# Convolution tiles spread over three engines, and seven weight units of the input projection split into two formats

### Which function is being tuned?

```python
def _layer(x, conv_prev, ...):
    h = _rmsnorm(x, g_mix)
    z = h @ w_in + b_in                    # 1024 -> 7168, fp32
    a_lin, a_gate, zb, g_a, g_b = columns of z
    glu = a_lin * sigmoid(a_gate)
    conv_in = concatenate([conv_prev, glu], axis=1)
    ya = depthwise_causal_conv(conv_in, conv_w, conv_b)      # 31 taps, 1024 channels
    ya = silu(layernorm(ya)) @ w_a_out
    u, v = split(gelu(zb));  v = layernorm(v)                # 1536 each
    yb = (u * chunk_spatial_mix(v, w_s, b_s)) @ w_b_out
    x = x + (sigmoid(g_a) * ya + sigmoid(g_b) * yb) @ w_o
    x = x + square(relu(rmsnorm(x) @ w_ff1)) @ w_ff2
    x = x + sigmoid(rmsnorm(x) @ w_ple_gate + b_ple_gate) * (p_l @ w_ple)
```

### What was edited?

Tiles 2, 5 and 6 of the convolution leave VectorE: ScalarE makes one product for each tap, in groups of 8, and GpSimd adds the groups and folds the sum. Units 12, 13 (V, tiles 24 to 27), 17, 19 (U, tiles 34, 35, 38, 39) and 21, 23, 25 (GATES, tiles 42, 43, 46, 47, 50, 51) are split, in two slots for `w_hi` and `w_lo`; the rows `h` are split once. The inputs of the mixing are loaded at the start of V and not within A, `p` at the end of V. The points at which norms, high parts and squares stand in each engine's order move by up to three tiles.

```diff
+EARLY_SPLIT = (12, 13, 17, 19, 21, 23, 25)
+EARLY_SLOTS = 2
...
-AUX_AT = {"v_mean": 32, "v_var": 36, "turn0": 42, "turn1": 42, "turn2": 43,
-          "mix0": 44, "mix1": 45, "mix2": 47, "mix3": 48, "c_mean": 49, "c_var": 54,
+AUX_AT = {"v_mean": 33, "v_var": 37, "turn0": 42, "turn1": 42, "turn2": 43,
+          "mix0": 44, "mix1": 45, "mix2": 47, "mix3": 48, "c_mean": 49, "c_var": 55,
...
+def slot_of(q):
+    return q % EARLY_SLOTS if q < N_EARLY else (q - N_EARLY + EARLY_SLOTS) % SPLIT_SLOTS
...
+EARLY_HIGH_AT = (18, 20, 28, 32, 36, 40, 44)
+B_HIGH_AT, B_LOW_AT = (49, 50, 52, 53, 57, 58), (55, 55, 55, 55, 57, 58)
...
+SIDE_TILES = (2, 5, 6)
+DVE_TILES = tuple(k for k in range(KD) if k not in SIDE_TILES)
+TAP_GROUP, PROD_ROWS = 8, 5
+SIDE_BEHIND = {4: ((0, 1), (0, 2)), 5: ((0, 3),), 7: ((1, 1),)}
+SIDE_GROUPS = -(-TAPS // TAP_GROUP)
+SIDE_SUMS = SIDE_GROUPS - 1 + 3
...
+            if j in EARLY_TILES:
+                return early_summed, EARLY_TILES.index(j) + 1
...
+                    pe.wait_ge(conv_step, len(DVE_TILES) * TAPS)
...
+            def of_h(stage, i):
+                j = FIRST[stage] + i
+                if j == EARLY_TILES[0]:
+                    pe.wait_ge(h_lo_done, 1)
+                    pe.wait_ge(h_16_done, 1)
+                if j in EARLY_TILES:
+                    split_product(stage, i, lambda k: h_hl[:, k].rearrange("p s t -> p (s t)"), lambda k: h_16[:, k, :], lambda k: ())
+                else:
+                    product(stage, i, lambda k: h[:, k, HIST:])
...
-                    if q < early_slots:
-                        act.wait_ge(vn_done, KB)
-                    elif q < SPLIT_SLOTS:
+                    earlier = earlier_split(q)
+                    if earlier is not None:
+                        act.wait_ge(*chunk_used(SPLIT[earlier]))
+                    elif q < N_EARLY:
+                        act.wait_ge(glu_done, 2 * KD)
+                    else:
                         act.wait_ge(gb_done, 4)
-                    else:
-                        act.wait_ge(*chunk_used(SPLIT[q - SPLIT_SLOTS]))
                     act.wait_ge(w_loaded[SPLIT[q] % SLOTS], 16 * (SPLIT[q] // SLOTS + 1))
...
+            def make_products():
+                for n, k in enumerate(SIDE_TILES):
+                    for tap in range(TAPS):
+                        group, at = divmod(tap, TAP_GROUP)
+                        if tap == 0:
+                            act.wait_ge(glu_done, 2 * (k + 1))
+                        if n == 0 and tap == 0:
+                            act.wait_ge(taps_loaded, 16)
+                            act.wait_ge(hist_placed, 1)
+                        earlier = SIDE_GROUPS * n + group - PROD_ROWS
+                        if at == 0 and earlier >= 0:
+                            tile, row = divmod(earlier, SIDE_GROUPS)
+                            act.wait_ge(side_added, SIDE_SUMS * tile + (row or SIDE_SUMS))
+                        dst, src, w = product_row(n, group)[:, at, :], glu[:, k, tap:tap + CHUNK], taps[:, k, tap:tap + 1]
+                        if tap == 0:
+                            made = act.activation(dst, src, ACT.Identity, scale=w, bias=taps[:, k, TAPS:TAPS + 1])
+                        else:
+                            made = act.activation(dst, src, ACT.Copy, scale=w)
+                        if at == TAP_GROUP - 1 or tap == TAPS - 1:
+                            made.then_inc(products_made, 1)
+                        yield
+            products = make_products()
+            def side_products(count):
+                for _ in range(count):
+                    next(products, None)
...
-                if i == 1:
+                    if j >= 2 * (SIDE_TILES[0] + 1):
+                        side_products(5)
+            act.wait_ge(h_done, KD // X_PIECE)
+            act.activation(h_hl[:, :, 0, :], h[:, :, HIST:], ACT.Copy).then_inc(h_hi_done, 1)
+            def evacuate(stage, i, dst, func, bias, made):
+                j = FIRST[stage] + i
+                if j in EARLY_TILES:
+                    act.wait_ge(early_summed, EARLY_TILES.index(j) + 1)
+                    act.activation(dst, early_row(j), func, bias=bias, scale=DOWN).then_inc(made, 1)
+                else:
+                    done(j)
+                    act.activation(dst, bank(j), func, bias=bias).then_inc(made, 1)
+            for i in range(KB):
+                j = FIRST["V"] + i
+                evacuate("V", i, vt[:, i, :], ACT.Gelu_apprx_tanh, col(B_V, i), v_done)
+                if i == 0:
                     act.dma_start(wm[:, :, :], io["ws_t"]).then_inc(wm_loaded, 16)
                     act.dma_start(ws[:, :, :, :].rearrange("p k t s -> p (k t s)"), io["ws_s"]).then_inc(ws_loaded, 16)
                     act.dma_start(bs_p[:, :, :].rearrange("p g t -> p (g t)"), io["bs_p"].partition_broadcast(P)).then_inc(bs_loaded, 16)
                     act.dma_start(bs_s[:, :, :], io["bs_s"]).then_inc(bs_loaded, 16)
+                if i == KB - 1:
+                    act.wait_ge(window_copied, 2)
+                    act.dma_start(io["window"], window_rows).then_inc(glu_stored, 16)
                     act.dma_start(pt[:, :, :], io["p"]).then_inc(p_loaded, 16)
-            def evacuate(stage, i, dst, func, bias, made):
-                j = FIRST[stage] + i
-                done(j)
-                act.activation(dst, bank(j), func, bias=bias).then_inc(made, 1)
-            for i in range(KB):
-                evacuate("V", i, vt[:, i, :], ACT.Gelu_apprx_tanh, col(B_V, i), v_done)
-            act.wait_ge(window_copied, 2)
-            act.dma_start(io["window"], window_rows).then_inc(glu_stored, 16)
+                side_products(4)
+                high_parts(HIGH_AFTER.get(j, []))
+            side_products(len(SIDE_TILES) * TAPS)
...
+                high_parts(HIGH_AFTER.get(FIRST["U"] + i, []))
+            act.wait_ge(side_added, SIDE_SUMS * len(SIDE_TILES))
...
+            def add_products(n, group):
+                k, count = SIDE_TILES[n], min(TAP_GROUP, TAPS - group * TAP_GROUP)
+                sums, row, step = product_row(n, 0), product_row(n, group), SIDE_SUMS * n + group
+                pool.wait_ge(products_made, SIDE_GROUPS * n + group + 1)
+                if group > 1:
+                    pool.wait_ge(side_added, step - 1)
+                pool.tensor_tensor(sums[:, 0:count, :], sums[:, 0:count, :], row[:, 0:count, :], ALU.add).then_inc(side_added, 1)
+                if group == SIDE_GROUPS - 1:
+                    pool.wait_ge(side_added, step)
+                    pool.tensor_tensor(sums[:, 0:4, :], sums[:, 0:4, :], sums[:, 4:8, :], ALU.add).then_inc(side_added, 1)
+                    pool.wait_ge(side_added, step + 1)
+                    pool.tensor_tensor(sums[:, 0:2, :], sums[:, 0:2, :], sums[:, 2:4, :], ALU.add).then_inc(side_added, 1)
+                    pool.wait_ge(side_added, step + 2)
+                    pool.tensor_tensor(conv[:, k, 0:CHUNK], sums[:, 0, :], sums[:, 1, :], ALU.add).then_inc(side_added, 1)
...
+                for n, group in SIDE_BEHIND.get(i, ()):
+                    add_products(n, group)
...
+            low_of = h_hl[:, :, 0, :].bitcast(F32)
+            pool.wait_ge(h_hi_done, 1)
+            pool.tensor_tensor(h_hl[:, :, 1, :], h[:, :, HIST:], low_of, ALU.subtract).then_inc(h_lo_done, 1)
+            for group in range(2, SIDE_GROUPS):
+                add_products(1, group)
+            pool.wait_ge(wm_loaded, 16)
+            pool.affine_select(out=wm[:, :, :], in_=wm[:, :, :], compare_op=ALU.is_ge, fill=0.0, base=0,
+                               pattern=[[0, GROUPS], [1, CHUNK]], channel_multiplier=-1).then_inc(wm_masked, 1)
+            pool.wait_ge(ws_loaded, 16)
+            for t in range(DEC_S - 1):
+                pool.memset(ws[:, :, t, t + 1:], 0.0).then_inc(ws_masked, 1)
+            for group in range(1, SIDE_GROUPS):
+                add_products(2, group)
...
+            def low_half(q, part):
+                high, lower, raw = split_part(q, part)
+                dve.wait_ge(w_hi_done, 2 * q + part + 1)
+                dve.scalar_tensor_tensor(out=lower, in0=raw, scalar=UP, in1=high.bitcast(F32),
+                                         op0=ALU.mult, op1=ALU.subtract).then_inc(w_lo_done, 1)
+            def early_low(c):
+                for part in range(2):
+                    low_half(SPLIT.index(c), part)
+            def early_sum(j):
+                n = EARLY_TILES.index(j)
+                if n >= 4:
+                    back = EARLY_TILES[n - 4]
+                    made = {"V": v_done, "U": u_done, "GATES": gate_done}[stage_of_tile(back)]
+                    dve.wait_ge(made, back - FIRST[stage_of_tile(back)] + 1)
+                done(j)
+                dve.tensor_reduce(early_row(j), bank(j, 2 * N).rearrange("p (s t) -> p t s", s=2), AX_X, ALU.add).then_inc(early_summed, 1)
+            dve.wait_ge(taps_loaded, 16)
+            for _ in range(TAPS):
```

(127 more changed lines are left out.)

### What did one profiled run look like?

One profiled execution on the slowest core, in us unless ns is written; L12 is line 12 of the kernel. 1 busy time (PEld: TensorE's weight loads), 2 busy tenths in 40 slices (PEclk: granted clock), 3 DMA queues, 4 the chain that ended last, 5 costly groups with the idle time before them and its releaser, 6 DMA issues.

```text
span 298.8 us, 6598 instructions; the slowest of 8 cores (295.4 to 298.8 us)
## 1 busy us (share of the span) xinstructions
PE 287.1 (96%) x2634; PEld 281.9 (94%) x2634; DVE 249.7 (84%) x568; ACT 165.2 (55%) x302; POOL 56.8 (19%) x91
## 2 busy tenths in 40 slices
PE   8999999999999999699999999999999999999992
PEld 8899999999999999699999999999999999999991
DVE  1659999999999751688669789999999999994784
ACT  3511213222469217539454598595959688876383
POOL 1021422000000005000026461252425210021000
PEclk9999999999999999789999999999999999999998
DMA  6999999999999999819999999999999999995001
GB/s 173 310 335 329 277 338 340 349 341 359 324 329 324 337 311 344 265 69 294 317 352 354 277 334 338 338 338 311 341 331 339 334 339 339 338 330 193 0 3 72
DMA packets 13711, 87.16 MB, mean 292 GB/s; under 512 B 1648, under 2 KB 2416, under 8 KB 3824
## 3 DMA queue, kind: packets, MB, share of 16 engines
q1 hardware_dynamic: 12240, 83.70, 84.3%
q10 hardware_dynamic: 1440, 3.04, 3.4%
HBM read 85.13 MB, written 1.60 MB: 290 GB/s over the span
## 4 chain that ended last, share of the span: by engine, by line
DVE 47%; PE 37%; ACT 9%; DMA 3%; issue 2%; POOL 1%; ACTq 0%; DVEq 0%; POOLq 0%
DVE acc L889 16%; DVE w_lo L940 14%; PE acc L456 14%; PE acc L431 13%; PE acc L464 7%; ACT w_hi L622 3%; DMA x<-x_in 3%; DVE halves L1047 2%; DVE relu L1052 2%; ACT vn L671 2%; DVE f L933 1%; DVE sq L828 1%; PE acc L575 1%; DVE vsq L828 1%; PE aux L511 1%
## 5 line engine op out<-in xcount | busy, mean ns | idle before, releaser
L431 PE MATMUL acc<-h,weights_ring 128*128 128x132 f32 (+1 forms) x832 | 103.0, 285 | 0.0
L431 PEld LDWEIGHTS acc<-h,weights_ring 128*128 128x128 f32 x832 | 102.2, 194 | 0.0
L940 DVE SCALAR_TENSOR_TENSOR w_lo<-weights_ring,w_hi 128x1024 f16<-128x1024 f32 x80 | 98.2, 1268 | 1.2 <-ACT w_hi L622 1.1
L622 ACT ACTIVATE w_hi<-weights_ring 128x1024 fp32r<-128x1024 f32 x80 | 79.7, 1047 | 8.8 <-PE acc L464 7.5
L889 DVE SCALAR_TENSOR_TENSOR acc<-glu,taps,acc 128x128 f32<-128x128 f32 x232 | 60.6, 350 | 0.0
L456 PE MATMUL acc<-f_hl,w_hi 128*128 128x264 f32 x256 | 35.4, 290 | 0.2 <-DVE f L933 0.2
L456 PE MATMUL acc<-xg_hl,w_hi 128*128 128x264 f32 x224 | 33.9, 293 | 0.1
L456 PEld LDWEIGHTS acc<-f_hl,w_hi 128*128 128x128 f32 x256 | 32.2, 189 | 0.4 <-POOL f_hl L797 0.4
L456 PEld LDWEIGHTS acc<-xg_hl,w_hi 128*128 128x128 f32 x224 | 28.8, 189 | 0.3 <-DVE relu L1052 0.3
L797 POOL TENSOR_TENSOR f_hl<-f,f_hl 128x264 fp32r<-128x264 f32 x16 | 19.1, 1191 | 34.2 <-ACT f L731 34.2
L431 PE MATMUL acc<-gate_b,weights_ring 128*128 128x132 f32 x160 | 19.1, 278 | 0.0
(11 more groups left out here) (131 smaller groups left out, 344.8 us busy)
## 6 DMA issues: line engine op xcount, KB each, us to landing
weights_ring<-weights_in SPq DMA_DIRECT2D x77, 1024.0 KB, 14.4
weights_ring<-first_tiles_in SPq DMA_DIRECT2D x4, 512.0 KB, 9.3
v_out<-vn ACTq DMA_DIRECT2D x1, 792.0 KB, 10.5
wm<-ws_t_in ACTq DMA_DIRECT2D x1, 512.0 KB, 10.6
bs_p<-bs_p_in ACTq DMA_DIRECT2D x1, 512.0 KB, 18.7
x<-x_in SPq DMA_DIRECT2D x1, 324.0 KB, 4.7
x<-x_in ACTq DMA_DIRECT2D x1, 324.0 KB, 7.6
y_out<-m SPq DMA_DIRECT2D x1, 264.0 KB, 2.1
```

What stands on the lines that cost most here:

```text
L431: last = pe.matmul(bank(j, n), w, operand(k), start=k == 0, stop=k == depth - 1)
L622: act.activation(high, raw, ACT.Copy, scale=UP).then_inc(w_hi_done, 1)
L940: dve.scalar_tensor_tensor(out=lower, in0=raw, scalar=UP, in1=high.bitcast(F32), op0=ALU.mult, op1=ALU.subtract).then_inc(w_lo_done, 1)
```

### How fast was the old version?

| what | value |
|---|---|
| median of three runs | 299.95 us |
| the profiled execution's own time / its span | 300.53 us / 298.8 us |
| busy: PE, DVE, ACT, POOL | 287.1, 249.7, 165.2, 56.8 us |
| 15 to 50 us: DVE, ACT, POOL busy | 31.82, 7.77, 10.16 of 35 us |
| 50 to 75 us: DVE, ACT, POOL busy | 24.83, 5.21, 0.00 of 25 us |
| 75 to 100 us: DVE, ACT, POOL busy | 23.85, 16.25, 0.00 of 25 us |
| 100 to 125 us: PE, DVE busy, granted clock | 22.27, 11.64 of 25 us, 0.95 |
| 125 to 135 us: PE, DVE busy, granted clock, DMA share | 10.00, 8.18 of 10 us, 0.77, 0.26 |
| waits of PE, 40 to 135 us: `aux` for `total` of DVE | 3.2 us in two, the longer 2.7 us |

### Did it help?

Slower: a run takes 2.3% more time than it did.

The changed kernel takes 307.06 us (median, 306.42 at the lowest), the kernel before 300.16 us over all its runs: a ratio of 1.0229, 95% interval 1.0206 to 1.0251. It is slower by 6.9 us. The spans of its cores are 303.3 to 305.1 us, against 295.4 to 298.8 us before. Some executions, with cores at a mean granted clock of 0.81 to 0.90, took 317 us or more: they are in no ratio, move no median given here by over 0.25 us, and leave two of seven times for the sample block moved and none for the first run of the turned copies.

What follows compares the result with a forecast made beforehand. The prediction took PE to set the pace between stages A and B, with VectorE having little to spare in V; 10 - 1 - 4 - 2 = 3 us gained gave 297 us, range 291.5 to 302.5.

Steps and rivals of the forecast that it cites:

- PE sets the pace, and what arises before B reaches the end: Between stages A and B PE sets the pace; the gain is handed on by B, PE's own chain.
- The split units save 4.7 us: Before B: seven units in split form take 7 x 0.67 = 4.7 us off PE.
- Up to 5.4 us from the end of GATES: End of GATES: c_var one tile later, gb's high parts three earlier; up to 2.7 + 2.7 = 5.4 us should go.
- Tile 24 waits 1 us for residues: Stage V: VectorE reaches its weight residues at 59 to 61 us; tile 24, starting about 59.5, waits 1 us.
- The time that the sum held for the 16-bit copy of `h`: VectorE before tile 24's weight residues: h_16, an estimate of 0.9 us, counted among its work from 20.8 us.
- 4 us of waiting for the second unit's residues: Residues behind sample products, a reduction and a sum, some 5 us: PE wants them at 65 us, gets them near 69.
- 2 us at turn2: At turn2: ScalarE's high parts delay the turned copies, 2 us of waiting.
- 10 - 1 - 4 - 2 = 3 us gained: Whole kernel: at most 10 us of gains, less waits at tile 24, second unit's residues and turn2, gives 3 us.
- The strongest way to the other side: ScalarE runs late in V, the norms slip, each wait costs clock again: 304 us; slower by over 2%: 0.09.

Runs made afterwards that it cites:

- the first run of the turned copies: Changed kernel with ScalarE copying the turned v right behind vn, ahead of the table load, two evacuations and unit 23's high parts: 320.4 to 321.0 us, left out.
- both moves: Changed kernel with the sample tokens' block moved behind unit 21's residues and the turned v copied right behind vn: 298.48 us, ratio 0.9939 to the kernel before.

### Why was the prediction wrong?

The prediction was 297 us, 291.5 to 302.5, with a small gain as the likeliest case. Measured were 307.06 us against 300.16, a loss of 6.9 us.

**The main cause.** The seven split units take less of PE, but their residues and high parts stand in the in-order streams of VectorE and ScalarE, ahead of or behind work that PE also needs in order. PE waits 4.4 us at tile 26, in stage V, for a residue that VectorE makes only after its block for the sample tokens, and 4.2 us at turn2 (the third product that turns v, in GATES) for copies that ScalarE makes only after other work. Behind both the clock falls to 1.2 GHz, worth 5.0 us on the slowest core. With the seven units native the same kernel took 296.07 us, 11 us less; with the units split and only those two orders mended, 298.48 us, 8.6 us less.

**PE sets the pace, and what arises before B reaches the end: right.** From B's start to the end every kernel took 168.6 to 169.3 us.

**The split units save 4.7 us: nearly right per product, but not won.** Eight high and eight residue products took 0.98 + 0.50 us where nothing waited, 1.48 us against 1.80 us for a native tile, 4.5 us for 14 tiles. Even with the two waits mended, the kernel with split units stayed 2.4 us behind the one without.

**Up to 5.4 us from the end of GATES: mostly right, partly by luck.** PE's wait for the sum of squares (c_var) fell from 2.7 to 0.8 us, and the last native tile behind it took its normal 1.80 us. But PE came late to that place, held up twice before: with only the turned copies moved ahead the same wait was 1.84 us and the tile behind it 3.31 us on the slowest core, and with both orders mended the wait was 1.81 us. With the units native there was no wait.

**Tile 24 waits 1 us for residues: the size was right by luck, the cause was not.** Its residues cost 0.2 us. Tiles 25 and 26 waited 0.8 and 0.4 us for banks that ScalarE emptied late, busy first with the high parts of unit 13 and then with convolution products. The time that the sum held for the 16-bit copy of `h`, 0.9 us, stood on no row; the copy took 2.42 us.

**4 us of waiting for the second unit's residues: right** (4.4 us). With the sample block alone moved out of V that wait was gone, U started at 68.4 us and not 74.3, and the kernel took 302.0 and 302.4 us.

**2 us at turn2: too small by half** (4.2 us). The cause was named, ScalarE's high parts ahead of the turned copies. But they are 2.0 us of the 4.2 between the end of vn (101.4 us) and the copies (105.6 us); a table load of 1.3 us and two evacuations stand there as well. With the copies directly behind vn the wait was 0.4 us and the time 304.79 us.

**The step that failed: the sum "10 - 1 - 4 - 2 = 3 us gained" had no term for the clock.** From gains of 10 us it took off the waits at tile 24, for the second unit's residues and at turn2. The prediction reckoned with 2.7 us of clock loss behind a wait of 2.7 us in the kernel before, and then put two waits, of 4 and 2 us, into the new kernel without that price. The clock cost 5.0 us on the slowest core. The strongest way to the other side that it names did say that clock losses might repeat, but put the time with them at 304 us; for slower by over 2% the chance was 0.09. The second fault is a size: the waits summed to 11.3 us and not to 7, with 2.2 us of the difference at turn2. Redone with what was measured: 11.3 us of waits and 5.0 us of clock, less 4.5 us of split products, less the 3.6 us of waits and 2.7 us of clock that the kernel before had, is 5.5 us slower up to B; B started 6.2 us later. 0.7 us is not assigned.

### What carries over to other kernels?

When faster products need preparation by other engines, write down for each product when its preparation can be ready, in the order of that engine's stream, and compare it with the time at which PE arrives: the engine's mean load says nothing. With the order mended VectorE had the time in V; one block of 5.6 us, needed much later, stood in the wrong place. Price each remaining wait of some microseconds of PE with the clock that may follow it, and look again after each repair, since the next late sum can take part of the gain.

### What did the runs show of the hardware?

**A wait costs again afterwards, but not always.** After waits of 4.4 and 4.2 us the granted clock was 0.50 over 3.9 us and 0.61 over 7.7 us on the slowest core. The length of the wait alone doesn't settle it. In the kernel before, all eight cores waited 2.7 us at c_var; the two tiles behind it took, in the timelines, 6.5 us on the slowest core, 4.9 to 5.4 us on six, and on core 2, where the granted clock stayed at 1.00, the 3.8 us of undisturbed tiles. After 1.8 us at the same place in the kernel with the turned copies first, six cores lost more than 1 us on the next tile and two lost nothing; in the kernel with both moves three lost it (3.25 to 3.63 us) and five did not (1.96 us). The Trainium skill, "TensorE: Matmul & The Clock Gate", section "What's actually happening", names 1.2 and 2.4 GHz as the two states; the 0.50 agrees. How the clock decides, no run here shows.

**A VectorE sum of two SBUF operands can stand until GpSimd is done.** Timelines of the changed kernel, GpSimd first, then VectorE:

```profile
65.99 2.34 POOL L886 TENSOR_TENSOR prod<-prod 128x1024 f32<-128x1024 f32 x1 [1.44 <-ACT prod L713]
```

```profile
66.00 1.18 DVE L1067 TENSOR_REDUCE conv<-sq 128x32 f32<-128x992 f32 x1
...
67.35 1.03 DVE L1070 TENSOR_TENSOR conv<-conv,taps 128x32 f32<-128x32 f32 x1
```

The sum of 32 elements at L1070 ends at 67.35 + 1.03 = 68.38 us, when the add of GpSimd ends (65.99 + 2.34 = 68.33). In the kernel with both moves the same instructions ran while GpSimd was idle:

```profile
95.12 1.39 DVE L1089 TENSOR_TENSOR sq<-glu,taps 128x248 f32<-128x248 f32 x4
96.54 1.19 DVE L1091 TENSOR_REDUCE conv<-sq 128x32 f32<-128x992 f32 x1
97.76 0.19 DVE L1093 TENSOR_TENSOR conv<-conv,taps 128x32 f32<-128x32 f32 x1
```

The sum took 0.19 us in place of 1.03. With the seven units native it took 0.74 us, and again it ended (65.23 us) when an add of GpSimd did (65.17 us). The four products take 1.39 us alone, and 632 ns each on average, 2.5 us in all, beside GpSimd's work. So about 2 us of the sample block's 5.6 us in V are the price of running beside GpSimd. The reduction, with one SBUF operand, took 1.18 us beside the same add and 1.19 us without it. The Trainium skill, "SBUF — State Buffer", section "Who interferes with whom", says that a VectorE instruction with two SBUF inputs contends with a GpSimd instruction that reads SBUF, and that the order of issue decides who blocks; these rows agree. The convolution steps, which read one operand from PSUM, kept their pace: 39.2 us for 145, 0.27 us each, against 0.26 before. The 16-bit copy of `h` took 2.42 us, beside GpSimd's add too; no run has it without one, so its cause stays open. What the contention alone costs the kernel was not tried.
